# Modulation rows summed over the partitions by a two-column operand, in a transformer-like trunk

**Trace summary.** How to read it: one execution, slowest core, us unless ns; L and a number is a source line. 1 busy time by engine, 2 the same in 40 slices (tenths; PEclk the granted TensorE clock), 3 DMA queues, 4 the chain that set the end, 5 groups by cost and what they waited for, 6 DMA issues and landing times.

```text
span 2565.6 us, 42492 instructions
## 1 busy us (share of the span) xinstructions
PE 2457.0 (96%) x18917; PEld 2381.3 (93%) x18917; DVE 1487.0 (58%) x2322; ACT 730.8 (28%) x926; POOL 227.9 (9%) x242
## 2 busy tenths in 40 slices
PE   7999999899899999999999999998889998999998
PEld 2999999888799899999989999998878998999997
DVE  3776775545754677663367667745456557343334
ACT  2322122423322431212242222224233235222222
POOL 1110110200000211000021101011000003000001
PEclk9999999999999999999999999999999999999999
DMA  8455553221123255552245455432112223323222
GB/s 263 132 154 150 168 165 93 82 69 40 54 83 99 83 150 153 150 148 78 79 117 160 142 166 165 133 94 67 56 40 83 83 75 97 93 68 105 83 74 69
DMA packets 401157, 279.90 MB, mean 109 GB/s; under 512 B 10090, under 2 KB 379218, under 8 KB 400846
## 3 DMA queue, kind: packets, MB, share of 16 engines
q1 hardware_dynamic: 379027, 204.73, 27.9%
q0 software_dynamic: 18432, 67.12, 8.6%
q10 hardware_dynamic: 3515, 5.34, 0.6%
HBM read 273.74 MB, written 3.40 MB: 108 GB/s over the span
## 4 chain that ended last, share of the span: by engine, by line
PE 86%; DVE 7%; ACT 4%; issue 1%; DMA 1%; SPq 0%; POOL 0%; ACTq 0%; DVEq 0%
PE acc L484 77%; PE acc L794 3%; PE ps_mod L545 2%; ACT w_hi L863 1%; DVE tmp L1252 1%; DVE w_lo L1169 1%; ACT h_hi L892 1%; PE ps_sum L666 1%; PE acc L509 1%; DVE rstd L1245 1%; DVE rstd L1495 1%; DMA ada_raw<-in_w_ada 0%; ACT tmp L898 0%; PE ps_mod L560 0%; DVE h_lo L1274 0%
## 5 line engine op out<-in xcount | busy, mean ns | idle before, releaser
L484 PE MATMUL acc<-h_hi,w_hi 128*128 128x272 f32 x3648 | 1055.2, 289 | 8.7 <-ACT rstd L1058 3.9
L484 PE MATMUL acc<-h_lo,w_hi 128*128 128x272 f32 x3648 | 1052.2, 288 | 0.0
L484 PE MATMUL acc<-h_hi,w_lo 128*128 128x272 f32 x3648 | 1051.8, 288 | 0.0
L484 PEld LDWEIGHTS acc<-h_hi,w_hi 128*128 128x128 f32 x3648 | 688.9, 189 | 11.1 <-issue 10.3
L1169 DVE TENSOR_TENSOR w_lo<-raw,w_hi 128x2048 fp32r<-128x2048 f32 x218 | 499.2, 2290 | 333.8 <-ACT w_hi L863 333.8
L484 PEld LDWEIGHTS acc<-h_lo,w_hi 128*128 128x128 f32 x3648 | 688.7, 189 | 0.0
L484 PEld LDWEIGHTS acc<-h_hi,w_lo 128*128 128x128 f32 x3648 | 687.2, 188 | 0.0
L863 ACT ACTIVATE w_hi<-raw 128x2048 fp32r<-128x2048 f32 x224 | 427.9, 1911 | 322.1 <-PE acc L484 210.5
L484 PE MATMUL acc<-u_lo,w_hi 128*128 128x272 f32 x1408 | 405.5, 288 | 0.0
L484 PE MATMUL acc<-u_hi,w_lo 128*128 128x272 f32 x1408 | 405.3, 288 | 0.0
L484 PE MATMUL acc<-u_hi,w_hi 128*128 128x272 f32 x1408 | 404.7, 287 | 0.0
(11 more groups left out here) (189 smaller groups left out, 2495.1 us busy)
## 6 DMA issues: line engine op xcount, KB each, us to landing
raw<-in_w_up SPq DMA_DIRECT2D x176, 512.0 KB, 5.3
ada_raw<-in_w_ada POOLq DMA_DIRECT2D x128, 512.0 KB, 4.1
raw<-in_w_in SPq DMA_DIRECT2D x72, 512.0 KB, 4.8
raw<-in_w_down SPq DMA_DIRECT2D x64, 384.0 KB, 4.2
raw<-in_w_down SPq DMA_DIRECT2D x64, 320.0 KB, 3.4
raw<-in_w_o SPq DMA_DIRECT2D x32, 256.0 KB, 2.8
ada_raw<-in_w_ada SPq DMA_DIRECT2D x10, 512.0 KB, 5.8
raw<-in_w_pool_out SPq DMA_DIRECT2D x16, 256.0 KB, 2.9
```

The lines of the kernel that those rows point to most:

```text
L484: last = mm(out, ws(a, kk), xs(b, kk), start=(kk == 0 and n == 0), stop=(kk == nk - 1 and n == 2))
```

**Timings so far.**

| | before |
|---|---|
| time, median of 3 runs | 2567.04 us (2565.49 to 2568.1) |
| profiled execution, own time | 2567.52 us |
| span in the profile | 2565.6 us |
| TensorE busy (products / weight loads) | 2457.0 us (96%) / 2381.3 us (93%) |
| VectorE, ScalarE, GpSimd busy | 1487.0, 730.8, 227.9 us |
| the chain that ended last, by engine | PE 86%, DVE 7%, ACT 4% |
| products of modulation chunks (L545) | 512 records, 58.9 us |
| window 200 to 300 us, a feed-forward stretch | PE 100.00, DVE 70.20, ACT 22.73, POOL 8.67 us |

**Reference program.**

```python
def layer(x, c, start, ...):
    mod = (jax.nn.silu(c) @ w_ada + b_ada).reshape(B, N_MOD, 1, D)      # w_ada: 1024 x 9216 per layer
    h = rmsnorm(x, norm_g[0]) * (1 + mod[:, 1]) + mod[:, 0]
    x = x + 0.5 * mod[:, 2] * swiglu(h, w_up1, w_down1)
    h = rmsnorm(x, norm_g[1]) * (1 + mod[:, 4]) + mod[:, 3]
    ...                                                                  # pooling and retention branches
    x = x + mod[:, 5] * (merged @ w_o)
    h = rmsnorm(x, norm_g[2]) * (1 + mod[:, 7]) + mod[:, 6]
    x = x + 0.5 * mod[:, 8] * swiglu(h, w_up2, w_down2)
    return x, new_buf, new_state
```

**Modification.** The sum over the partitions is made differently. ScalarE rounds each condition's accumulator to `ada_hi`, GpSimd forms `ada_lo`, and TensorE holds a two-column operand (`pick`: one column of ones, one of zeros) and moves both parts past it, 512 columns each. Four such products sum up in `ps_misc` to two rows of 512; ScalarE copies them into `acted`, and TensorE turns them with four transposes into the columns of `ps_mod`. The steps of a chunk stand at places of their own, from the fourth to the ninth after its first load. GpSimd does its subtractions among its load issues, and for the last chunk of a long stage among the additions of squares. VectorE reuses an accumulator once it is split, and works out the coefficients at a later place. Four small copies that make `pick` are added at the start.

```diff
 PLACES = 4 * HK + 2 * KD
-LATE = 3
+ROUND_AT, SUM_AT, LINE_AT, TURN_AT, COEF_AT = (4, 6), (5, 7), 8, 9, 8
+LAST_DOWN = 4 * HK + KD - 4
+def chunk_at(todo, place, offset):
+    n, behind = divmod(place - offset, 4)
+    return n if not behind and 0 <= n < len(todo) else None
 class Tally:
...
+        pick = sb("pick", [2, 2], F32R)
...
+            ada_hi, ada_lo = sb("ada_hi", [512], F32R, st), sb("ada_lo", [512], F32R, st)
...
+        ada_rounded = sem("ada_rounded")
+        ada_split = sem("ada_split")
+        line_summed = sem("line_summed")
+        line_copied = sem("line_copied")
+        pick_ok = sem("pick_ok")
...
                 pool.tensor_tensor(h_lo[:, kk, own], scaled_x(q), h_hi[:, kk, own].bitcast(F32), ALU.subtract)\
                     .then_inc(h_ready[1], 1)
-            def add_squares(first):
+            def add_squares(first, todo=()):
                 squared.step(2)
                 for n in range(1, KD - 1):
+                    for g in range(2):
+                        late = chunk_at(todo, LAST_DOWN + 2 * (n - 1), ROUND_AT[g])
+                        if late is not None:
+                            low_part(late, g)
                     pool.wait_ge(x_squared, squared.at(n - 1))
                     if n >= 2:
                         pool.wait_ge(sq_added, added.at())
...
                     added.step()
                 squared.step(KD - 2 if first else KD - 1)
-            def turn(first=False, last=False):
-                add_squares(first)
+            def turn(first=False, last=False, todo=()):
+                add_squares(first, todo)
                 if not last:
                     for q in range(1, 2 * KD, 2):
                         odd_h(q)
...
                                        ALU.add).then_inc(doubled, 1)
                     src, span = dst[:, :], 2 * span
-            ada, = tallies(1)
+            ada, rows_ = tallies(2)
             ada.step(DIRECT)
+            def low_part(n, g):
+                rows_.step()
+                pool.wait_ge(ada_rounded, rows_.at())
+                pool.tensor_tensor(ada_lo[:, :], ada_acc[n % 2][:, g, :], ada_hi[:, :].bitcast(F32), ALU.subtract)\
+                    .then_inc(ada_split, 1)
+            def ada_low(n):
+                for g in range(2):
+                    if 4 * n + ROUND_AT[g] < LAST_DOWN:
+                        low_part(n, g)
             def bring(layer, stage):
-                for l, c in moved(layer, stage):
+                todo = moved(layer, stage)
+                for n, (l, c) in enumerate(todo):
                     for kp in range(4):
+                        if kp == 3 and n:
+                            ada_low(n - 1)
                         slot = ada.n % RING
                         pool.wait_ge(ada_used, ada.at(1 - RING))
                         pool.dma_start(ada_raw[slot][:, :, :], ada_source(l, c, kp)).then_inc(ada_landed[slot], 16)
                         ada.step()
+                if todo:
+                    ada_low(len(todo) - 1)
             turn(first=True)
             for layer in range(DEPTH):
                 bring(layer, 0)
-                turn()
+                turn(todo=moved(layer, 0))
                 for g in range(GROUPS):
                     window_sums(g, layer)
                 turn()
                 bring(layer, 2)
-                turn(last=layer == DEPTH - 1)
+                turn(last=layer == DEPTH - 1, todo=moved(layer, 2))
         @block.tensor
         def _(pe):
-            unit, ada, pair0, pair1, squares, h0, h1, u_t, tails, yp_t, mask_t, y_t, gn_t, side_t, layers, \
-                seconds, added = tallies(17)
+            unit, pair0, pair1, squares, h0, h1, u_t, tails, yp_t, mask_t, y_t, gn_t, side_t, layers, \
+                seconds, added, sums, lines = tallies(18)
             pairs, hs = (pair0, pair1), (h0, h1)
             mm = pe.matmul
...
             def mods(todo, place):
-                n, behind = divmod(place - LATE - 3, 4)
-                if behind or not 0 <= n < len(todo):
-                    return
-                ada.step(4)
-                pe.wait_ge(ada_used, ada.at())
-                c = todo[n][1]
+                n = chunk_at(todo, place, TURN_AT)
+                if n is not None:
+                    c = todo[n][1]
+                    lines.step()
+                    pe.wait_ge(line_copied, lines.at())
+                    for b in range(4):
+                        last = pe.matmul(mod_cols(c // CHUNKS, (c % CHUNKS) * 4 + b, 1)[:, 0, :],
+                                         acted[0:2, b // 2, 1, b % 2 * P:(b % 2 + 1) * P], ident[0:2, 0:2], is_transpose=True,
+                                         start=True, stop=True)
+                    last.then_inc(mods_summed, 1)
                 for g in range(2):
-                    for b in range(4):
-                        last = mm(mod_cols(c // CHUNKS, (c % CHUNKS) * 4 + b, 1)[:, 0, g:g + 1],
-                                  ada_acc[n % 2][:, g, b * P:(b + 1) * P], const[:, K_ONE:K_ONE + 1],
-                                  start=True, stop=True)
-                last.then_inc(mods_summed, 1)
+                    if chunk_at(todo, place, SUM_AT[g]) is not None:
+                        sums.step()
+                        pe.wait_ge(ada_split, sums.at())
+                        for e, part in enumerate((ada_hi, ada_lo)):
+                            last = mm(ps_misc[0:2, :], pick[:, g, :], part[:, :], start=(g == 0 and e == 0),
+                                      stop=(g == 1 and e == 1))
+                        last.then_inc(line_summed, 1)
             def direct_rows(c):
...
                     last = pe.matmul(mod_cols(0, j, 1)[:, 0, :], mod_row[0:2, j // 4, (j % 4) * P:(j % 4 + 1) * P],
                                      ident[0:2, 0:2], is_transpose=True, start=True, stop=True)
                 last.then_inc(rows_turned, 1)
-                ada.step(DIRECT)
             def column_sum(part, *hfs):
...
                         outs(i)
             pe.wait_ge(ones_ok, 1)
+            pe.wait_ge(pick_ok, 4)
             pe.wait_ge(rows_copied, 2 * DEPTH)
             pe.wait_ge(row_copied, 2)
             column_sum(0, 0, 1)
...
-            land0, land1, pair0, pair1, norms, added, scale_t, pf_t, y_t, gated_t, gn_t = tallies(11)
+            land0, land1, pair0, pair1, norms, added, scale_t, pf_t, y_t, gated_t, gn_t, chunks, lines, rounded = tallies(14)
...
                 if last_half:
                     square(n, (acc_free[p], pairs[p].at(1)))
-            def ffn(s, last_stage):
+            def modulation(todo, place):
+                for g in range(2):
+                    n = chunk_at(todo, place, ROUND_AT[g])
+                    if n is not None:
+                        if g == 0:
+                            chunks.step()
+                            act.wait_ge(ada_used, DIRECT + 4 * chunks.at())
+                        rounded.step()
+                        if rounded.n >= 2:
+                            act.wait_ge(line_summed, rounded.at(-1))
+                        act.activation(ada_hi[:, :], ada_acc[n % 2][:, g, :], ACT.Copy).then_inc(ada_rounded, 1)
+                if chunk_at(todo, place, LINE_AT) is not None:
+                    lines.step()
+                    act.wait_ge(line_summed, 2 * lines.at())
+                    act.activation(acted[0:2, :, 1, 0:2 * P], ps_misc[0:2, :].rearrange("p (a n) -> p a n", a=2), ACT.Copy)\
+                        .then_inc(line_copied, 1)
+            def ffn(s, last_stage, todo):
                 def swish(p):
                     wait_group(p)
                     act.activation(acted[:, p, 0, :], acc[:, 2 * p, 0:HT], ACT.Silu).then_inc(acted_ok, 1)
                 for half in range(2):
+                    place = half * (2 * HK + KD) - 4
                     for n in range(HK):
                         if half == 0 and n == 0:
                             for q in range(KD, 2 * KD):
...
                             split((half + n + 1) % 2)
                         for hf in range(2):
                             swish(hf)
+                            modulation(todo, place + 2 * n + hf)
+                    place += 2 * HK
                     split(half)
                     for n in range(KD - half):
                         down_steps(n, n % 2, half == 1)
...
                             act.activation(rstd[:, 0:1], eps, ACT.Sqrt)
                         if not (half == 1 and last_stage and n >= KD - 2):
                             split((half + 1 + n) % 2)
+                        modulation(todo, place + n)
+                modulation(todo, place + KD - 1)
             def middle():
                 def head(hd):
...
                 if layer == 0:
                     act.wait_ge(ident_in, 16)
                 turn(0, layer == 0)
-                ffn(0, False)
+                ffn(0, False, moved(layer, 0))
                 if layer == 0:
```

(18 more changed lines are left out.)

**Forecast.** TensorE was taken to bound the feed-forward stretches. New terms 0.94, 0.3 and 0.2 us, summed as 1.42 against 1.79 per chunk, save 0.37 us, 12 us over 32 chunks: 2555 us expected, between 2547 and 2564.

**Effect.** The kernel needs nearly the same time, 0.19% less.

The changed kernel takes 2561.81 us, median of 12 runs (2559.49 to 2563.58), against 2566.78 us for the kernel before, median of 12 runs beside it. The ratio is 0.9981, with a 95% interval from 0.9973 to 0.9989: faster by 5.0 us, where 12 were forecast.

The account below looks back on a forecast made before the run.

Parts of the forecast that it names:

- The exchange on TensorE: Each modulation chunk in the feed-forward stretches: 1.79 us before, 1.42 after, 0.37 us less, 12 us for 32 chunks.
- a product of 512 columns: New modulation sums on TensorE: about 0.235 us each at the 272-column pace, 0.94 us for a chunk's four.
- four transposes: End of a chunk's sum on TensorE: 0.3 us for four, taken from 1.2 us for 16 of the kind.
- Three breaks a chunk: TensorE's stream broken three times per chunk and not once, at 0.085 us each, about 0.2 us.
- The helpers off the path: ScalarE rounds in some 0.6 us, GpSimd subtracts in under 1.8, both starting 6 us before TensorE wants the result.
- The modulation load that GpSimd now issues behind these subtractions: Every fourth load, perhaps landing about 1 us after VectorE asks; given no cost, as VectorE idles by 30% there.
- The forecast's way to a slower kernel: TensorE standing at the new waits, 1 us for each of 32 chunks: about 2587 us; slower given 0.07.
- the sum of the exchange is the whole of the change: Whole kernel: the 12 us saved on TensorE's chunks taken as the kernel's gain, giving 2555 us.
- the pace of the other products: Feed-forward stretches on TensorE: one 272-column product starts every 0.125 us without a gap.

**Why the prediction was wrong, though its own sum held.**

- **The exchange on TensorE: right in its sum.** Forecast was a chunk at 1.79 us before and 1.42 after, 0.37 us less, 12 us for 32 chunks (the printed terms, 0.94, 0.3 and 0.2, make 1.44). Measured, by the distances between starts, are 1.78 and 1.37 us, and 13.0 us for all. The terms: a product of 512 columns past the two-column operand takes 0.23 us (forecast 0.235), so a chunk's four take 0.93 with their breaks; four transposes add 0.43 (forecast 0.3, and 0.2 for all breaks). Three breaks a chunk were forecast and there are about two, 67 for the 32 chunks, because most transposes stand directly ahead of the next chunk's products. That the sum came out within 0.05 us is in part luck. The Trainium skill, "TensorE: Matmul & The Clock Gate", section "Wait — 56ns, not 53.3ns?", gives back-to-back products as columns / 2.4 GHz + 2.5 ns, 215.7 ns for 512 columns; this trace has 230 ns in the rounded type at a granted clock of 1.00, and the measurement decides.
- **The helpers off the path: right.** ScalarE rounds 128x512 in 0.62 us (forecast 0.6), GpSimd subtracts in 1.73 us on average (forecast under 1.8; 16 of the 64 take 2.9), and TensorE has no idle time before any new product or transpose. The modulation load that GpSimd now issues behind these subtractions made VectorE wait 0.4 us in all. The forecast's way to a slower kernel, TensorE standing at the new waits, did not happen.
- **What failed: the step that the sum of the exchange is the whole of the change.** It took the pace of the other products, one every 0.125 us, as given. The change makes them slower. Its new 16-byte tile `pick` pushes every tile declared behind it by 32 bytes, and the products whose moving operand is `u_hi` or `u_lo`, in the down projections, start every 125.4 ns and no longer every 124.2. That is 4.9 us; all distances of up to 150 ns together give back 5.6 of the 13.0 us, and the longer ones 0.7. **This is the main cause of the small gain, by what the traces add up to.** (The remaining 1.7 us are between traces and medians: the profiled executions are 6.6 us apart, the medians 5.0.) It shows in the last feed-forward stage, where no modulation work exists: the 528 products of a down product take 66.31 us against 65.44, at full clock and with no gap.
- **Shown by runs without the change.** The old kernel with 32 unused bytes at that place, and nothing else, took 2576.7 us against 2567.8, 8.9 us more. With the 32 bytes directly ahead of `u_hi`, so that only `u` and the modulation buffers behind it moved, it took 2575.4 against 2567.3, and the down product without modulation work again took 66.31 us. The changed kernel with `u` moved by another 32 bytes went back to one product every 124.3 ns and took 2559.6 us, 7.8 us less than the old one. With all tiles behind `pick` moved on by another 32 bytes, it had the same pace and took 2560.2 us against 2567.8, 7.7 less. The pace came back in full, but the time did not. With `u` alone moved, that is only 2.3 us less than the changed kernel without the 32 bytes (2.8 by the differences from the old one), where 5 were expected.
- **What stays open: the time with the quick pace.** Compared at one placement, each kernel by its difference from the old one that ran beside it, the change is worth 13.8 us with `u` at a multiple of 64 bytes (8.9 us more without the change, 5.0 less with it), which is near the 13 us less that the traces show at the breaks. With `u` 32 bytes past a multiple of 64 it is worth only 7.7 to 7.8, though the traces have 13 us less at the breaks there too. They have 3.0 and 3.6 us more in distances over 150 ns.
- **The clock is not shown as the reason.** It may take part: the mean granted clock with `u` put back is 0.984, against 0.987 and 0.986 for the old kernel beside it. Among the runs of the old kernel itself, a mean clock lower by 0.001 goes with 1.7 us more on one chip (18 runs) and 0.9 on the other (13), so an estimate for the lower clock is 5 and 2 us. The stretches at the lower level (1.2 and not 2.4 GHz) stand at the ends of stages, in the middle stage and at both ends of the kernel, and TensorE had stood idle for 2 us or more shortly before each of those in the old kernel. But of the two changed kernels with `u` put back, only the one with all tiles behind `pick` moved has its loss in and beside such stretches (4.3 us); the one with `u` and the buffers behind it moved has 0.2 us there. So why the quick pace comes with longer gaps was not settled.
- **How the place of `u` acts is open too:** `h`, moved from a multiple of 64 bytes to 32 past one, kept a mean of 125.3 ns against 125.2; and since the weights began at a multiple of 64 in every run, the place of `u` by itself and its place against the weights can't be told apart.

**What to carry to other kernels.**

A small persistent tile moves every tile that is allocated behind it, and a shift of 1% in the pace of the down products, under a quarter of all products here, is as large as a careful change (8.9 us against 5.0). So keep the start of the large operands, by padding, where it was modulo 64 bytes, and compare two kernels by the number of products in a stretch that the change doesn't touch: if that differs, suspect the layout, as the measured difference may not be the change's own. The exchange itself carries over: to sum over the partitions, four 512-column products with a two-column stationary operand and four small transposes are cheaper here (1.37 us for two conditions) than sixteen passes that each load a 128x128 block for one column (1.78 us).

**What was unexpected of the hardware.**

The pace of full-clock, gapless products changed with the place of a moving operand: 124.2 to 124.3 ns for 272 columns with `u_hi` at 32 bytes past a multiple of 64 (four traces), 125.4 to 125.8 with it at a multiple of 64 (three traces). With `m_hi` and `m_lo` it is 125.2 and 126.1 ns for the same shift. For `h` the mean moved by only 0.1 ns, the other way.

VectorE and GpSimd hinder each other when both read two operands in SBUF. VectorE's `u_lo` subtraction took 443 ns in the old kernel and 697 ns on average in the changed one:

```profile
L1160 DVE TENSOR_TENSOR u_lo<-prod,u_hi 128x272 fp32r<-128x272 f32 x176 | 78.0, 443 | 6.1
L1228 DVE TENSOR_TENSOR u_lo<-prod,u_hi 128x272 fp32r<-128x272 f32 x176 | 122.6, 697 | 6.1
```

The 46 that begin inside GpSimd's new subtraction take 1.41 us on average, the other 130 still 443 ns. It goes the other way too: GpSimd's subtraction takes 1.35 us on average, but 2.87 in the 16 cases in which it begins inside VectorE's two-operand `w_lo` subtraction. The changed kernel's timeline:

```profile
153.59 0.30 DVE L1226 CAST u_hi<-prod 128x272 fp32r<-128x272 f32 x1
153.68 1.37 POOL L463 TENSOR_TENSOR ada_lo<-ada_acc,ada_hi 128x512 fp32r<-128x512 f32 x1 [11.58 <-ACT ada_hi L1007]
153.93 1.42 DVE L1228 TENSOR_TENSOR u_lo<-prod,u_hi 128x272 fp32r<-128x272 f32 x1
```

The VectorE instruction starts inside GpSimd's and ends at 155.35 us, 0.30 us behind the end of that one: it lasts nearly 1 us longer than the 0.44 us it takes alone. The Trainium skill, "SBUF — State Buffer", section "Who interferes with whom", says that a VectorE instruction with two SBUF inputs contends with a GpSimd instruction that reads SBUF, and calls the contention on the shared port pair an exclusive lock. The trace agrees: the later one ends only after the first has, though 0.30 us behind it and not the full 0.44. It cost 45 us of VectorE's time and, as far as TensorE's stream shows, little of the kernel's: all distances over 150 ns add 0.7 us.
